# In the first block of each odd layer: u ahead of the convolution, the spatial product ahead of the variance

## What was changed

Three edits, for the two steps 9 and 27 alone. TensorE's order behind the previous step's output projection was conv, transpose 0, u, mean, transpose 1, gd, variance, spatial; it is now u, conv, transpose 0, gd, mean, transpose 1, spatial, variance. The slot table has a line for these steps to match, so the slots and what is waited for change hands: u now takes the slot of v, conv that of O0, mix that of u, and the next step's za that of conv. VectorE does the product of u and silu(gc) ahead of the bf16 copy of the convolution instead of behind the mean's subtraction.

```
 PESEQ = ...
          "odd": ("za", "zb", "gc", "v", "O0", "O1", "conv", "u", "gd", "mix"),
+         "odd first": ("za", "zb", "gc", "v", "O0", "O1", "u", "conv", "gd", "mix"),
...
-        for name in PESEQ["even" if st.par == 0 else "odd samples" if st.kind == "s" else "odd" if st.nx is not None else "odd last"]:
+        for name in PESEQ["even" if st.par == 0 else "odd samples" if st.kind == "s" else "odd last" if st.nx is None else "odd first" if st.begins else "odd"]:
...
+            elif st.begins:
+                inproj(st, 4)
+                conv(st)
+                h_turn(st.nx, 0)
+                inproj(st, 5)
+                ln_mean(st)
+                h_turn(st.nx, 1)
+                spatial(st)
+                ln_var(st)
             elif st.kind == "p":
                 conv(st)
                 h_turn(st.nx, 0)
                 inproj(st, 4)
                 ln_mean(st)
                 h_turn(st.nx, 1)
                 inproj(st, 5)
                 ln_var(st)
...
-            if st.nx is not None:
+            if st.nx is not None and not st.begins:
                 spatial(st)
...
-                if st.kind == "s":
+                if st.kind == "s" or st.begins:
                     gate(st)
                 bf_copy(st)
                 if st.kind == "p":
                     ln_center(st)
-                    gate(st)
+                    if not st.begins:
+                        gate(st)
```

## The computation

```
h = rms_norm(x, pre_g);  z = h @ w_in            # 1024 -> 6 * 512
u, v, gc, za, zb, gd = split(z, 6)
vn = layer_norm(v);  yc = u * (tril(W_s) @ vn + b) * silu(gc)      # chunks of 128 rows
glu = za * sigmoid(zb);  y = depthwise_conv31(glu) + dw_b
yd = silu(layer_norm(y)) * silu(gd)
o = concat(yc, yd) @ w_out;  x = x + rms_norm(o, post_g)
```

## Where the time went without the edit

| | us |
|---|---|
| median of 3 runs (lowest to highest) | 1198.7 (1198.52 to 1198.92) |
| the profiled execution's own time | 1196.68 |
| its span, first to last instruction, slowest core (core 2) | 1195.6 |
| spans of the 8 cores | 1185.9 to 1195.6 |
| PE busy | 1100.1 (92%) |
| DVE busy | 706.4 (59%) |
| ACT busy | 476.8 (40%) |
| L317 PE, input projections | 684.6 in 6336 matmuls |
| L408 PE, convolutions | 69.3 in 2304 matmuls, idle before 17.7 |
| L428 PE, idle before, core 2 | 2.7 |

### Profiler output for the unedited kernel

The page is one execution under the profiler, slowest core; times in us unless marked ns, Lnnn a source line. Parts: engine busy times, 40 slices in busy tenths (PEclk is TensorE's granted clock), DMA queues, the critical chain, the costliest instruction groups (busy, mean ns, idle before and its releaser), DMA issues.

```text
span 1195.6 us, 28100 instructions; the slowest of 8 cores (1185.9 to 1195.6 us)
## 1 busy us (share of the span) xinstructions
PE 1100.1 (92%) x10995; PEld 852.5 (71%) x11032; DVE 706.4 (59%) x1043; ACT 476.8 (40%) x765; POOL 175.6 (15%) x336
## 2 busy tenths in 40 slices
PE   3499989999899996999989999899999999799996
PEld 2377777777677875777777777777767887577782
DVE  3357876777355554555467777767645555455545
ACT  2234343333344452444434444344324444344433
POOL 2001121111111110111201122211210111111101
PEclk9799999999999999999999999999999999899998
DMA  9962633347945837545892153234795433733221
GB/s 157 173 144 72 143 126 88 80 114 124 219 112 128 161 91 180 99 112 115 175 182 89 72 132 119 74 85 108 132 212 144 116 110 110 181 85 108 75 47 71
DMA packets 71298, 145.43 MB, mean 122 GB/s; under 512 B 7264, under 2 KB 40928, under 8 KB 71136
## 3 DMA queue, kind: packets, MB, share of 16 engines
q1 hardware_dynamic: 37312, 108.83, 30.8%
q0 software_dynamic: 33856, 34.80, 22.2%
HBM read 115.57 MB, written 40.50 MB: 131 GB/s over the span
## 4 chain that ended last, share of the span: by engine, by line
PE 75%; DMA 9%; DVE 4%; issue 4%; ACT 3%; SPq 2%; POOL 2%; ACTq 0%; DVEq 0%; POOLq 0%
PE U L317 47%; PE U L350 14%; PE U L408 5%; DMA BIG<-XEB 3%; PE U L327 3%; DMA RING<-w_in 3%; PE HT L367 2%; SPq L1228 2%; DMA BIG<-sgu_ln_b 1%; DMA XT<-xp 1%; ACT HB L531 1%; DVE U L761 1%; POOL RING L1074 1%; PE ML L439 1%; PE U L391 1%
## 5 line engine op out<-in xcount | busy, mean ns | idle before, releaser
L317 PE MATMUL U<-H,RING 128*128 128x256 bf16 (+1 forms) x6336 | 684.6, 269 | 21.5 <-DMA RING<-w_in 9.1
L317 PEld LDWEIGHTS U<-H,RING 128*128 128x128 bf16 x6336 | 591.7, 99 | 92.2 <-issue 25.0
L350 PE MATMUL U<-RING,YB 128*128 128x512 bf16 x1038 | 231.7, 381 | 2.2 <-DVE YB L793 1.0
L350 PEld LDWEIGHTS U<-RING,YB 128*128 128x128 bf16 x1056 | 103.2, 98 | 124.0 <-issue 5.4
L761 DVE SCALAR_TENSOR_TENSOR U<-U,SM,GPOST 128x1024 f32<-128x1024 f32 x68 | 87.8, 1291 | 48.2 <-POOL SM L1097 47.8
L519 ACT ACTIVATE H<-HT 128x1024 bf16<-128x1024 bf16 x68 | 69.8, 1027 | 86.8 <-PE HT L367 86.8
L751 DVE SCALAR_TENSOR_TENSOR HB<-XT,SM,GPRE 128x1024 bf16<-128x1024 f32 x68 | 84.5, 1282 | 22.9 <-POOL SM L1086 22.8
L1083 POOL TENSOR_SCALAR SM<-SM 128x2 f32<-128x2 f32 (+1 forms) x36 | 8.5, 237 | 601.8 <-ACT HB L531 601.8
L550 ACT ACTIVATE T<-U 128x1024 bf16<-128x1024 f32 x68 | 69.5, 1022 | 64.1 <-PE U L350 58.5
L764 DVE TENSOR_TENSOR XT<-XT,U 128x1024 f32<-128x1024 f32 x68 | 83.1, 1222 | 7.1
L408 PE MATMUL U<-BIG,WP 128*32 128x256 bf16 (+1 forms) x2304 | 69.3, 283 | 17.7 <-DMA BIG<-XEB 16.7
(11 more groups left out here) (95 smaller groups left out, 880.2 us busy)
## 6 DMA issues: line engine op xcount, KB each, us to landing
y_p<-XT SPq DMA_DIRECT2D x64, 512.0 KB, 3.9
RING<-w_in POOLq DMA_DIRECT2D x24, 1024.0 KB, 16.6
XT<-y_p SPq DMA_DIRECT2D x48, 512.0 KB, 5.3
BIG<-XEB SPq DMA_DIRECT2D x64, 287.0 KB, 5.2
XT<-xp SPq DMA_DIRECT2D x16, 512.0 KB, 5.9
RING<-w_out POOLq DMA_DIRECT2D x8, 1024.0 KB, 40.8
BIG<-XEB SPq DMA_DIRECT2D x8, 608.0 KB, 10.8
GPRE<-norm_pre SPq DMA_DIRECT2D x4, 512.0 KB, 8.9
```

What stands on the lines that cost most here:

```text
L317: ins = pe.matmul(u4(st, name)[:, g, :], lhsT=RING[:, slot(st, c), k, g * 128:(g + 1) * 128], rhs=H[:, st.si % 2, k, 0:st.n], start=(k == ...
L350: ins = pe.matmul(un(st, name)[:, hf * 512:(hf + 1) * 512], lhsT=y_in(st)[:, k, ti * 128:(ti + 1) * 128], rhs=RING[:, slot(st, 6 + hf), k, ...
```

## Measured

About level: a run takes 0.29% more time than it did.

The changed kernel's median is 1202.49 us, beside 1198.92 for the kernel before on the same chips (31 runs each). The ratio is 1.0029, with a 95% interval of 1.0018 to 1.0039: slower by 3.5 us (2.2 to 4.7). The forecast was +2.8 us. Medians here are of all executions, ratios of those alone in which no die ran at a lower clock. The profiled execution came from the slowest core again, core 2.

A forecast was written before the change was run, and what follows sets the result against it. TensorE, busy nearly all the time, was taken as the bound. On core 2, -1.3 - 1.4 + 4.4 = +1.7 us, +3.4 with one clock fall; +2.8 taken, 1198.7 + 2.8 = 1201.5, range 1199.0 to 1204.2 (8 in 10).

The forecast's parts named there:

- Part 1: Steps 9 and 27: u, put ahead of conv, starts right behind v's normalisation; gain 0.40 and 0.87 us, together 1.3.
- the 0.87 at step 27: Step 27, core 2: u starts at 891.34 where conv did at 892.21, a gain of 0.87 us.
- Part 2: Step 9, inside transpose 0: TensorE's 1.36 us stop, read as instructions arriving late behind conv, counted as gone.
- Part 2's bounds, 0 and -1.36: Step 9, core 2: the instruction stop either stays, changing nothing, or goes in full, saving 1.36 us.
- Part 3: Mean to variance, both steps: without gd's cover TensorE waits for ScalarE's square; loss 2.20 us each, 4.4 together.
- Part 4: Behind the variance's new stall of about 2.0 us: the clock may fall, costing 0 or 1.67 us per step.
- Rival A: Behind the new stalls: no fall of the clock, and step 9's stop gone; 1200.2 us (+1.5); chance 26%.
- Rival B: Conv waits for xn as well as for the clock, or both new stalls lose the clock; about 1204.4 us; 15%.
- The sum: Core 2: -1.3 - 1.4 + 4.4 = +1.7 us without a clock fall, +3.4 with one; +2.8 taken.
- Rival C: Before u and conv: v's normalisation comes earlier, both steps save 3.2 us; 1194.0 us; 9% together with Rival D.
- Rival D: Releaser named by the profile is the whole truth: u starts at the output projection's end; about 1193 us; 1 in 100.

## Afterwards

### Why the prediction was right or wrong

**Part 1, u ahead of conv: right, but for its size.** u follows v by 0.14 to 0.15 us on all cores (I had 0.24), conv's releaser is the addition or nothing, and the wait for it where the clock stays up is 1.40 (I had 1.46). The term that was mis-sized is the 0.87 at step 27. It is core 2's distance between v and RV in one execution; the other seven cores had conv 0.63 to 0.76 behind v, so u's start gained 0.5 to 0.6 there, as at step 9. By the end of conv 0.4 of it is left at step 9 and 0.2 at step 27 (means of eight cores), as the slow clock, or the wait for the addition in its place, cost 1.9 and 2.2 us on u where the slow clock had cost 1.8 and 1.9 on conv. A term read off one core of one execution should have been read off eight.

**Part 2, the stop at step 9: right.** It is gone on all cores. The reading of it, instructions that arrive late behind conv, came out too: the refill's packet ends 1.0 to 1.6 us before TensorE goes on. Counted in the trace, TensorE goes on with its instructions 5052 (step 9, before), 11196 (near 599 us, both kernels) and 16572 (step 27, after), each of which leaves 188 when divided by 256; the counts take in the waits. The Trainium skill, Runtime: NRT & Kernel Launch, section Instruction fetch mechanics, has it that instructions are refilled in blocks of 256 and that a crossing is mostly hidden. The block size agrees. That a crossing is hidden holds for most of them, and fails for some that come 12 to 52 instructions behind a convolution, whose 256 are issued in 3.7 us, or at its end: 0.4 to 4.3 us each. The three runs with more transposes show that the place in the stream has a part in it, and the crossings near a convolution without a stop show that it is not all.

**Part 2's bounds, 0 and -1.36, as if a stop could only go: wrong.** The same reasoning should have been run for step 27. Moving conv by u's 64 instructions took the crossing at step 9 from 12 instructions behind conv's end into conv, and the one at step 27 from 118 behind it to 52. There core 2 has a stop of 0.66, core 3 of 0.84, core 5 of 1.29, and no other core one over 0.3.

**Part 3, the variance: right.** 3.42 us from mean to variance against my 3.52, 1.92 idle at both steps on all 16 places, against 2.0; loss near 2.2. Only the sign for it was wrong: the idle time of the variance's line was to grow by 4.1 and grew by 1.5 on core 2, since the waits at other steps come and go. The halves of gd, and gd behind the mean, show that this is the cost and that its cause is the cover.

**Part 4, the clock: right as a mechanism and in its price, counted too low.** The price of a fall, 1.67, was met at about 1.7. But I allowed "one of several leading cores" one, and it was 8 of 16 places, 1.7 us on an average core. Rival A (no fall) is out by this. Rival B was right in its second half only, and for one core, core 4, on which both new stalls lost the clock; its 1204.4 is also 0.7 above what its own terms give, 1203.7 at most.

**The sum** of +2.8 came out at +3.5. Where it went shows in the means over eight cores from v to the next step. u and conv gave 0.7 where 1.3 was taken. The stop at step 9 gave 1.7 where 1.4 was taken: 1.24 of idle time, the rest is a slower restart and, on core 1, a slow clock behind its 4.32. The stops at step 27 cost 0.4 and had been left out. The variance cost 4.4, as forecast. The falls of the clock cost 1.7 where 2.8 - 1.7 = 1.1 was taken. That makes 4.1, which is 1.3 over the forecast and inside the 2.2 to 4.7 of the measurement. The +2.8 was set between two cases of core 2 and not added up from eight cores; that it lies as near as it does is in part luck. Rival C asked for the loads, and with them v, to be ready earlier. It did not happen; with v alone early, as the run with early v shows, RV would have held conv and nothing would have been saved. Rival D had u start at the end of the output projection. That would have needed v's normalisation ahead of other work on ScalarE and POOL, which this change does not touch.

### What to carry to other kernels

A filler between two dependent products is cover for whichever wait it stands over. Before it is moved, list all the waits it could stand over; if there are two, cut it in halves. Where two releasers lie within half a microsecond of each other, as v and RV here, taking the earlier away gives nothing, and the other's queue has to be moved too. Every edit that adds or moves instructions on TensorE also moves the places where it can stop for instructions, so compare idle time without a releaser in both kernels over the whole program before an order is judged.

### What the runs showed of the hardware

- TensorE's stops without a releaser over 0.3 us stand at counts of its instructions that are multiples of 256 apart (5052, 11196, 16572), 12 to 52 instructions behind the convolution's fast 256 or, on two cores of one run, at its end; they end 1.0 to 1.6 us after a packet of 16384 bytes on the instruction queue. Other crossings as near behind a convolution pass. 64 instructions more at the start took away the one at step 9 and the one near 599 us. A stop can also cost the clock: behind the 2.57 above, 30 matmuls took 5.12 where 32 take 3.65.
- After 1.92 us of idle the clock fell to its lower level in 8 of 16 places in the changed kernel and in 10 of 16 in the run with early v and u first. After the 0.37 and 0.17 of the run with gd in halves it did not fall in any. A wait of that length costs either itself or itself and 1.7 us more.
- The Trainium skill, Perfetto Trace Analysis, section Identifying Dependency Chains, says that an instruction waiting on several engines may carry its further waits in front of it. The streams of this kernel agree: conv has three such waits, nt, rv and wp4. The view names the last to end, RV's DMA, by 0.4 us; with the other, v, taken away the wait stayed, as the run with early v shows.
